# One sequence's mixer beside the other sequence's FFN, with H in DRAM and engine orders placed at build time

**Profile.** The page is one execution under the profiler, slowest core; times in us unless marked ns, Lnnn a source line. Parts: engine busy times, 40 slices in busy tenths (PEclk is TensorE's granted clock), DMA queues, the critical chain, the costliest instruction groups (busy, mean ns, idle before and its releaser), DMA issues.

```text
span 6070.3 us, 79110 instructions; the slowest of 8 cores (6048.4 to 6070.3 us)
## 1 busy us (share of the span) xinstructions
PE 5194.6 (86%) x26568; PEld 2546.0 (42%) x26568; DVE 2965.8 (49%) x5098; ACT 1555.7 (26%) x2797; POOL 101.5 (2%) x180
## 2 busy tenths in 40 slices
PE   4998777779989996799749996777799899967999
PEld 2554222235545543355325542222355455433554
DVE  2434677744343446433324346777543434474334
ACT  2112555521131122111121125555311311131111
POOL 0000000000000000000000000000000000000000
PEclk9999666689999998899879997666899999988999
DMA  5210200032121102211151102000321211012111
GB/s 120 35 22 7 30 12 6 6 63 42 32 42 22 32 15 39 42 29 25 43 132 22 35 7 30 12 6 6 63 42 27 40 29 32 15 39 39 25 32 56
DMA packets 60985, 205.27 MB, mean 34 GB/s; under 512 B 13984, under 2 KB 34784, under 8 KB 44464
## 3 DMA queue, kind: packets, MB, share of 16 engines
q0 software_dynamic: 40848, 167.85, 16.1%
q1 hardware_dynamic: 19744, 32.36, 1.6%
HBM read 342.80 MB, written 16.78 MB: 59 GB/s over the span
## 4 chain that ended last, share of the span: by engine, by line
PE 71%; DVE 13%; ACT 7%; issue 5%; DMA 2%; another core or an unknown queue 1%; DVEq 0%; ACTq 0%; POOL 0%; SPq 0%; POOLq 0%
PE ps L339 20%; PE ps L341 20%; PE ps L360 19%; PE ps L572 2%; DVE sb L293 2%; ACT sb L519 2%; PE ps L705 2%; DVE sb L363 2%; PE ps L285 2%; ACT sb L283 2%; DVE sb L665 1%; DVE sb L548 1%; DVE sb L516 1%; DVE sb L512 1%; DVE sb L509 1%
## 5 line engine op out<-in xcount | busy, mean ns | idle before, releaser
L346 DVE TENSOR_TENSOR sb<-sb,ps 128x384 bf16<-128x384 f32 (+2 forms) x880 | 512.3, 584 | 2025.5 <-ACT sb L344 1926.4
L360 PE MATMUL ps<-sb 128*128 128x384 bf16 (+2 forms) x7040 | 1341.7, 342 | 118.2 <-DVE sb L363 115.2
L339 PE MATMUL ps<-sb 128*128 128x384 bf16 (+2 forms) x7040 | 1393.6, 342 | 28.3 <-DVE sb L346 14.3
L341 PE MATMUL ps<-sb 128*128 128x384 bf16 (+2 forms) x7040 | 1378.4, 339 | 0.0
L344 ACT ACTIVATE sb<-ps 128x384 f32<-128x384 f32 (+2 forms) x880 | 452.4, 514 | 3110.7 <-PE ps L341 3108.7
L363 DVE SCALAR_TENSOR_TENSOR sb<-ps,sb 128x384 f32<-128x384 f32 (+2 forms) x1920 | 1070.2, 585 | 122.5 <-PE ps L360 39.5
L360 PEld LDWEIGHTS ps<-sb 128*128 128x128 bf16 x7040 | 670.5, 98 | 746.7 <-issue 260.9
L339 PEld LDWEIGHTS ps<-sb 128*128 128x128 bf16 x7040 | 692.9, 99 | 580.9 <-issue 52.0
L341 PEld LDWEIGHTS ps<-sb 128*128 128x128 bf16 x7040 | 691.0, 98 | 547.0 <-issue 11.0
L293 DVE SCALAR_TENSOR_TENSOR sb<-sb 128x384 bf16<-128x384 f32 (+2 forms) x480 | 273.8, 644 | 471.9 <-ACT sb L291 471.9
L283 ACT ACTIVATE sb<-sb 128x384 bf16<-128x384 f32 (+2 forms) x480 | 239.4, 540 | 657.8 <-PE ps L285 187.0
(11 more groups left out here) (68 smaller groups left out, 2154.3 us busy)
## 6 DMA issues: line engine op xcount, KB each, us to landing
sb<-wg POOLq DMA_DIRECT2D x40, 1024.0 KB, 10.1
sb<-wu POOLq DMA_DIRECT2D x40, 1024.0 KB, 16.5
sb<-wd POOLq DMA_DIRECT2D x40, 1024.0 KB, 22.0
outT<-sb SPq DMA_DIRECT2D x8, 1536.0 KB, 5.6
sb<-xT SPq DMA_DIRECT2D x4, 1536.0 KB, 49.4
sb<-bband SPq DMA_DIRECT2D x8, 768.0 KB, 4.3
sb<-xT POOLq DMA_DIRECT2D x4, 1536.0 KB, 8.4
sb<-wg POOLq DMA_DIRECT2D x8, 512.0 KB, 6.4
```

Source lines behind the costliest of these rows:

```text
L339: h.matmul(ps[:, 2 * p, :n], lhsT=slot_g[s][:, j, kc, :], rhs=XN[:, kc, t0:t0 + n], start=(kc == 0), stop=(kc == KC - 1))
L341: ins = h.matmul(ps[:, 2 * p + 1, :n], lhsT=slot_u[s][:, j, kc, :], rhs=XN[:, kc, t0:t0 + n], start=(kc == 0), stop=(kc == KC - 1))
L346: c.op("dve", lambda h, p=p, j=j: h.tensor_tensor(out=actb[ab][:, j, :n], in0=sgb[p][:, :n], in1=ps[:, 2 * p + 1, :n], op=ALU.mult), reads ...
L360: ins = h.matmul(ps[:, bk, :n], lhsT=slot_d[s][:, j, m * 128:(m + 1) * 128], rhs=actb[ab][:, j, :n], start=(j == 0), stop=(j == S - 1))
```

**Timings so far.**

| quantity | value |
|---|---|
| time before, median of 2 runs | 6197.49 us (6062.06 and 6332.91) |
| profiled execution: time, span of its slowest core | 6071.87 us, 6070.3 us |
| granted TensorE clock, mean, each die | 0.900 and 0.901 of full speed |
| busy: TensorE, VectorE, ScalarE, GpSimd | 86%, 49%, 26%, 2% |
| chain that ended last, by engine | TensorE 71%, VectorE 13%, ScalarE 7%, issue 5% |
| DMA | 205.27 MB in packets; 342.80 MB read from HBM |

**Computes.**

```python
def windowed_gqa_attention(h, w_qkv, q_gain, k_gain, sink, w_o):
    q, k, v = jnp.split(h @ w_qkv, [...], axis=-1)
    q = rms_norm(q.reshape(B, L, N_KV_HEADS, GQA_GROUP, HEAD_DIM), q_gain) * (HEAD_DIM ** -0.5)
    k = rms_norm(k.reshape(B, L, N_KV_HEADS, HEAD_DIM), k_gain)
    ...
    s_band = jnp.einsum('bnqkgd,bnckd->bnkgqc', qb, kb).astype(f32)
    s_meta = jnp.einsum('bnqkgd,bmkd->bnkgqm', qb, km).astype(f32)
    ...
    p = jax.nn.softmax(jnp.concatenate([s_meta, s_band, sink_col], axis=-1), axis=-1)[..., :-1].astype(h.dtype)
    o_r = (jnp.einsum('bnkgqm,bmkd->bnqkgd', p[..., :N_META], vm)
           + jnp.einsum('bnkgqc,bnckd->bnqkgd', p[..., N_META:], vb))
    ...
    return jnp.concatenate([o_m, o_r], axis=1) @ w_o

def multiscale_pool_mixer(h, w_in, w_group, scale, w_out):
    uf = (h @ w_in).astype(f32).reshape(B, L, N_POOL_GROUPS, POOL_GROUP_DIM)
    ...
    pooled = (mean - uf).astype(h.dtype)
    mixed = jnp.einsum('blgc,gcd->blgd', pooled, w_group).reshape(B, L, D_MODEL)
    return (mixed * scale) @ w_out

def reference(...):
    h = jnp.concatenate([meta, x], axis=1)
    for i in range(DEPTH):
        h = h + 0.5 * swiglu(rms_norm(h, ffn_norm[i, 0]), w_gate_up[i, 0], w_down[i, 0])
        hn = rms_norm(h, mixer_norm[i])
        if i % N_MIXERS == 0:
            h = h + windowed_gqa_attention(hn, ...)
        else:
            h = h + multiscale_pool_mixer(hn, ...)
        h = h + 0.5 * swiglu(rms_norm(h, ffn_norm[i, 1]), w_gate_up[i, 1], w_down[i, 1])
    return h[:, N_META:]
```

**Patch.** H moves to DRAM: each stage reads its input tokens from there and writes its output there. An FFN is done in two units of about half a sequence (1,040 and 1,024 tokens). A unit norms its tokens in pieces of 208 or 256 into one XN buffer, computes all 22 hidden blocks and keeps the activations in SBUF, then does the down projection over all 22 blocks at once in PSUM and adds H once. Weights are loaded per unit. Silu becomes Tanh with one more VectorE operation; the reciprocal roots become a power on GpSimd. Attention projects q, k and v with tokens on the partitions (128 at a time), transposes q and k back on TensorE and keeps q in DRAM; two key/value heads are scored per step; the softmax reciprocal goes to VectorE. In the pooling mixer the input and group weights are multiplied together once. Operations are recorded in threads (F for FFN matmuls and activations, N for its norms, M for mixers, W for weight loads, and so on), and a list scheduler places each engine's order at build time, by modelled durations.

The core of the diff (all lines of the old build_program are removed):

```diff
+PRIO = {"C": 0, "MW": 1, "ML": 1, "MS": 2, "M": 3, "N": 4, "NL": 5, "R": 6, "S": 7, "W": 8, "F": 9}
+SEMLAT = 0.15
...
+    def place(self):
...
+        while left:
+            best = None
+            for k in keys:
+                t = ready[k]
+                if t is None:
+                    t = ready[k] = start_of(k)
+                    if t is None:
+                        continue
+                s = max(t, free[k[0]])
+                key = (s, PRIO[k[1]])
+                if best is None or key < best[0]:
+                    best = (key, k, s)
+            (_, k, s) = best
...
+            pos[k] += 1
+            free[o.eng] = s + o.dur
+            if o.nbytes:
+                dma_free = max(dma_free, s + o.dur) + o.nbytes / 230e3
+                o.end = max(s + o.dur + 2.0, dma_free + 1.0)
+            else:
+                o.end = s + o.dur + (0.1 if o.eng == "pe" else 0.0)
+            o.done = True
+            order[o.eng].append(o)
+            ready[k] = start_of(k)
+            if pos[k] >= len(fifo[k]):
+                keys.remove(k)
+            left -= 1
...
+def t_pe(*ns):
+    return sum(n / 2400.0 + 0.003 for n in ns)
+def t_dve(n):
+    return 0.16 + n / 960.0
+def t_act(n):
+    return 0.2 + n / 1200.0
...
+U0 = [(0, 400), (400, 384), (784, 256)]
+U1 = [(1040, 512), (1552, 512)]
+U0L = [(16, 512), (528, 512)]
+def subtiles(tiles):
+    t0 = tiles[0][0]
+    n = sum(x for _, x in tiles)
+    s = 208 if n == 1040 else 256
+    return [(t0 + i, s) for i in range(0, n, s)]
...
+        NW = 5
...
+        def ffn_unit(s, f, tiles, src, dst):
+            t0 = tiles[0][0]
+            nt = sum(n for _, n in tiles)
+            subs = subtiles(tiles)
+            XV = XN[:, 0:KC * nt].rearrange("p (k t) -> p k t", k=KC)
...
+            for i, (a, n) in enumerate(subs):
+                Hv = HN[:, 0:KC * n].rearrange("p (k t) -> p k t", k=KC)
+                Sv = SQ[:, 0:KC * n].rearrange("p (k t) -> p k t", k=KC)
+                R.dma("sp", "NL", "hn", [(Hv, h_ap(src, s, a, a + n))], 128 * KC * n * 4, reads=h_bufs(src, s, a, a + n), writes=[BHN])
...
+                def mm(h, Sv=Sv, n=n):
+                    for k in range(KC):
+                        ins = h.matmul(ps[:, 3, :n], lhsT=ONE, rhs=Sv[:, k, :], start=(k == 0), stop=(k == KC - 1))
+                    return ins
+                R.op("pe", "N", mm, t_pe(*[n] * KC), reads=[BSQ, Bc], writes=[BPS[3]])
+                R.op("act", "N", lambda h, n=n: h.activation(out=RX[:, :n], in_=ps[:, 3, :n], func=AF.Identity, scale=1.0 / D, bias=epsc),
+                     t_act(n) + 0.1, reads=[BPS[3], Bc], writes=[BRX])
+                R.op("pool", "N", lambda h, n=n: h.tensor_tensor(out=RY[:, :n], in0=RX[:, :n], in1=nhalf.to_broadcast([128, n]), op=ALU.pow),
+                     0.5 + n * 0.01, reads=[BRX, Bc], writes=[BRY])
+                for k in range(KC):
+                    R.op("dve", "N", lambda h, k=k, a=a, n=n, Hv=Hv: h.scalar_tensor_tensor(
+                        out=XV[:, k, a - t0:a - t0 + n], in0=Hv[:, k, :], scalar=gains[:, f, k:k + 1], in1=RY[:, :n], op0=ALU.mult, op1=ALU.mult),
+                        t_dve(n), reads=[BHN, BRY, Bc], writes=[bx[i]], also=k > 0)
...
+            for j in range(NJ):
+                w = nxt("w", NW)
+                Wv = Wt[w][1][:, 0:2048].rearrange("p (g k c) -> p g k c", g=2, k=KC)
+                R.dma("pool", "W", "w%d" % w, [(Wt[w][1][:, 0:2048], wgu[f, :, j, :])], 128 * 2048 * 4, writes=[BW[w]])
+                for ti, (a, n) in enumerate(tiles):
+                    pg = nxt("gu", 2)
+                    for g in range(2):
+                        def mm(h, g=g, pg=pg, a=a, n=n, Wv=Wv):
+                            for k in range(KC):
+                                ins = h.matmul(ps[:, 2 * pg + g, :n], lhsT=Wv[:, g, k, :], rhs=XV[:, k, a - t0:a - t0 + n], start=(k == 0), stop=(k == KC - 1))
+                            return ins
+                        R.op("pe", "F", mm, t_pe(*[n] * KC), reads=[BW[w]] + xbufs(a, n), writes=[BPS[2 * pg + g]])
+                    t = nxt("t", NT)
+                    T = Tt[t][1]
+                    R.op("act", "F", lambda h, pg=pg, n=n, T=T: h.activation(out=T[:, :n], in_=ps[:, 2 * pg, :n], func=AF.Tanh, scale=0.5),
+                         t_act(n), reads=[BPS[2 * pg]], writes=[BT[t]])
+                    R.op("dve", "F", lambda h, pg=pg, n=n, T=T: h.scalar_tensor_tensor(out=T[:, :n], in0=T[:, :n], scalar=1.0, in1=ps[:, 2 * pg, :n], op0=ALU.add, op1=ALU.mult),
+                         t_dve(n), reads=[BT[t], BPS[2 * pg]], writes=[BT[t]])
+                    R.op("dve", "F", lambda h, pg=pg, n=n, T=T, j=j, a=a: h.tensor_tensor(out=AV[:, j, a - t0:a - t0 + n], in0=T[:, :n], in1=ps[:, 2 * pg + 1, :n], op=ALU.mult),
+                         t_dve(n), reads=[BT[t], BPS[2 * pg + 1]], writes=[ACB[kx][j][ti]])
...
+            hb = h_new(dst, s, t0, t0 + nt)
+            for m in range(KC):
+                w = nxt("w", NW)
+                Wv = Wt[w][1][:, 0:2816].rearrange("p (j c) -> p j c", j=NJ)
+                R.dma("pool", "W", "w%d" % w, [(Wt[w][1][:, 0:2816], wd[f, :, m, :])], 128 * 2816 * 4, writes=[BW[w]])
+                r = nxt("r", NR)
+                Rv = Rt[r][1][:, 0:nt]
+                R.dma("sp", "R", "rl%d" % r, [(Rv, h_ap(src, s, t0, t0 + nt)[:, m, :])], 128 * nt * 4, reads=h_bufs(src, s, t0, t0 + nt, m), writes=[BR[r]])
+                for ti, (a, n) in enumerate(tiles):
+                    bk = nxt("dn", 3)
+                    for half in range(2):
+                        def mm(h, half=half, bk=bk, a=a, n=n, Wv=Wv):
+                            for j in range(11 * half, 11 * half + 11):
+                                ins = h.matmul(ps[:, bk, :n], lhsT=Wv[:, j, :], rhs=AV[:, j, a - t0:a - t0 + n], start=(j == 0), stop=(j == NJ - 1))
+                            return ins
+                        R.op("pe", "F", mm, t_pe(*[n] * 11), reads=[BW[w]] + [ACB[kx][j][ti] for j in range(11 * half, 11 * half + 11)], writes=[BPS[bk]])
+                    R.op("dve", "F", lambda h, bk=bk, a=a, n=n, Rv=Rv: h.scalar_tensor_tensor(
+                        out=Rv[:, a - t0:a - t0 + n], in0=ps[:, bk, :n], scalar=0.25, in1=Rv[:, a - t0:a - t0 + n], op0=ALU.mult, op1=ALU.add),
+                        t_dve(n), reads=[BPS[bk], BR[r]], writes=[BR[r]], also=ti > 0)
+                if dst < 5:
+                    R.dma("sp", "S", "rs%d" % r, [(hd[dst][s][:, m, t0:t0 + nt], Rv)], 128 * nt * 4, reads=[BR[r]], writes=[hb[m]])
+                else:
+                    R.dma("sp", "S", "rs%d" % r, [(outT[s, :, m, t0 - NM:t0 - NM + nt], Rv)], 128 * nt * 4, reads=[BR[r]], writes=[hb[m]])
...
+        def attention(s, first):
...
+            def part1(b):
...
+                R.op("act", "M", lambda h: h.activation(out=sv, in_=Hb, func=AF.Square), t_act(8 * nk), reads=[BHQ], writes=[bsb])
+                R.op("dve", "M", lambda h: h.tensor_tensor(out=xv, in0=Hb, in1=gains[:, 4, :].rearrange("p (k o) -> p k o", o=1).to_broadcast([128, KC, nk]), op=ALU.mult),
+                     t_dve(8 * nk), reads=[BHQ, Bc], writes=[bxq])
...
+                for bk, W_, bw, c0 in ((6, WKV, BWKV, 0), (4, WQ, BWQ, 0), (5, WQ, BWQ, 512)):
+                    def mm(h, bk=bk, W_=W_, c0=c0):
+                        for k in range(KC):
+                            ins = h.matmul(ps[:nk, bk, :], lhsT=xv[:, k, :], rhs=W_[:, k, c0:c0 + 512], start=(k == 0), stop=(k == KC - 1))
                         return ins
+                    R.op("pe", "M", mm, t_pe(*[512] * 8), reads=[bxq, bw], writes=[BPS[bk]])
...
+            def pv(o):
...
+                R.op("dve", "M", lambda h: h.reciprocal(out=rd[:, :W], in_=rd[:, :W]), 0.16 + 8 * W / 960.0, reads=[brd], writes=[brd])
+                return ri
...
+        def ffn(s, f):
+            src = (-1, 1, 2, 4)[f]
+            dst = (0, 2, 3, 5)[f]
+            for tiles in ((U0L if f == 3 else U0), U1):
+                ffn_unit(s, f, tiles, src, dst)
+        ffn(0, 0)
+        ffn(1, 0)
+        attention(0, True)
+        ffn(0, 1)
+        ffn(0, 2)
+        attention(1, False)
+        ffn(1, 1)
+        poolmix(0)
+        ffn(1, 2)
+        ffn(0, 3)
+        poolmix(1)
+        ffn(1, 3)
```

More of the change, by code:

```diff
@@ L18, with __init__ @@
 EPS = 1e-6
[L19 to L30, removed]
+MASKED = -1.0e7
+SLOPES = [2.0 ** (-8.0 * (h + 1) / 16.0) for h in range(16)]
 class Buf:
-    __slots__ = ("name", "w", "r", "lo", "hi", "ov", "grp")
-    def __init__(self, name, lo=None, hi=None, grp=None):
+    __slots__ = ("name", "w", "prev", "r", "lo", "hi", "ov", "grp", "excl")
+    def __init__(self, name, lo=None, hi=None, grp=None, excl=False):
         self.name = name
-        self.w = None
-        self.r = {}
+        self.excl = excl
+        self.w = []
+        self.prev = set()
+        self.r = []
+        self.grp = grp
         self.lo = lo
@@ L41, in __init__ @@
         self.ov = []
```

(304 more changed lines are left out.)

1041 lines of the change are left out of this document (437 added, 604 removed).

**Estimate beforehand.** TensorE was taken to bound the kernel: 3,823 us FFN plus 855 us mixers and norms, 4,680 us; about 15 us at each of 16 boundaries and some 80 us for start and first attention gave 5,000 us, range 4,720 to 5,450.

**After the run.** The kernel now needs 32.8% more time.

The kernel takes 8312.48 us in the median of 11 runs (8035.23 to 8549.2) against 6242.91 us before (10 runs beside it). The ratio is 1.328, with a 95% interval of 1.323 to 1.334.

A forecast was written before the change was run, and what follows sets the result against it.

The forecast's parts named there:

- the allowance of 15 us per half-sequence boundary: At each of 16 boundaries, about 15 us added while four or five norm pieces refill one XN buffer during the down projection.
- The way to the other side: GpSimd's power or loads much slower than modelled: norm pieces over 35 us, TensorE waits 90 us per boundary, 6,350 us; slower 0.05.
- TensorE's sum: TensorE's matmul work: 3,823 us for the FFN's 21,120 matmuls plus 855 us for mixers and norms, 4,680 us.
- 320 (16 x 15 + 80): TensorE's waiting: about 15 us at each of 16 boundaries, some 80 us for the start and first attention.
- The clock stayed high: TensorE's clock, 0.69 in a mixer window before, should stay high as the other sequence's FFN work fills the gaps.
- the forecast of a third: Weights read twice as often: their share of the DMA engines' time grows from 16.1% to about a third of the span.
- the forecast of some 15%: H traffic to and from DRAM adds some 15% to the DMA engines' time, which still fits.

**Why the prediction was wrong.**

The forecast was 5,000 us, between 4,720 and 5,450, faster by over 2% with a chance of 0.92; the kernel took some 8,056 us and became 33% slower.

**The main cause.** The reciprocal root of each norm was moved to GpSimd as a power, and that instruction takes 41.1 us on 128x256 and 33.5 us on 128x208, 70 times, and 68.2 us ten times in the pooling mixer. With an addition in its place, everything else unchanged, the kernel took 5,030 us instead of some 8,056: the power accounts for 3,030 us, more than the whole loss of 1,990 us against the kernel before. With the root on ScalarE, where the old kernel had it, the new one took 5,094 us.

**The step that failed** was the allowance of 15 us per half-sequence boundary, on the ground that the norm's pieces fit beside the down projection. The forecast gave the power no price of its own, so the allowance rests on the code's formula, 3.06 us for 256 columns. The power was 13 times longer: at the first boundary between two halves, four in a row with the rest of their chain needed 238 us where the down projection has 82 us of work, and TensorE was idle 132 us. With the root on ScalarE it was idle 1.0 us at the same boundary, so that it was the price that failed and not the idea that cheap pieces fit beside the down projection. The trace before had no arithmetic on GpSimd, only DMA issues and a few small memsets, so nothing in it bore that price out; a chance of 0.05 for slower was far too small for an unmeasured instruction that each of 16 serial boundaries waits for four or five times.

**The way to the other side was named, with a size too small.** The forecast said that with pieces over 35 us TensorE would wait 90 us a boundary, about 6,350 us in all. (Its own terms give 6,200 us, 4,680 + 16 x 90 + 80, or 6,440 with the 90 on top of the 15.) The mechanism was right. The sum left out three things: the powers of one half mostly started 45 to 88 us apart, with loads, squares and multiplications between them; the pooling mixer has ten such operations of 68 us on its own chain, and TensorE stood idle 661 us before the matmuls that read that norm (4 us with the addition); and the fixed orders lose more than the chain alone. With the true durations given to the scheduler and the instructions unchanged the kernel took 7,569 us. So 487 us of the loss came from orders placed by durations that were too short: TensorE's wait for drains that stood behind a late norm fell from 855 to 27 us, but most of that came back as waits for the norm itself. The other 2,540 us stay with the power, in an order that knows its length: GpSimd's powers hold 32% of that kernel's chain. Some 170 us of them at most are the clock that fell in the gaps (TensorE was busy 4,811 us there and 4,643 with the addition). Whether a better order could hide more of the power was not tested.

**What held.** With the root on ScalarE the kernel took 5,094 us, near the forecast of 5,000 and inside its range. TensorE's sum was forecast at 4,680 us, 3,823 us of it for the FFN; it was busy 4,662 us, 2,554 + 1,270 = 3,824 us of it in the FFN (20,064 matmuls instead of 21,120, since the last FFN leaves out the meta tokens and so needs four wider tiles instead of five). TensorE was idle 430 us, where the forecast allowed 320 (16 x 15 + 80); 97 of them lie in the first 115 us. The clock stayed high once the gaps were gone: 0.97 in the mean, against 0.90 before. VectorE was busy 48%. The DMA engines were busy 56% of the span: 35.5% in the queue of the weight loads, near the forecast of a third, and 20.5% in the queue of H, above the forecast of some 15%. The traffic more than doubled, 807 MB read from HBM against 343 MB, and still TensorE was busy 92%; DMA holds 11% of the chain, against 2% before. So the rewrite with the norms' root on ScalarE is worth about 980 us against the kernel before, and one instruction turned that into a loss of 1,990 us. (The small power in attention, 3.7 us each, is still there and holds 2.3% of the chain, some 117 us.) How much of the 980 comes from the mixer beside the other sequence's FFN, and how much from the fewer drains and the other changes made with it, no run separates.

**What to carry to other kernels.**

An operation that is new to a kernel has no row in its trace, and a duration written in its scheduler is an assumption: price it by one measured instance before moving it onto a chain that is repeated at every stage. When orders are fixed at build time, a duration that is too short hurts twice, by its own latency and by the ready work that is queued behind it in order (here 2,540 and 487 us). When a busy engine drops to two thirds, look for the engine that newly appears in the chain of waits, and swap its instruction for a cheap one of the same form in the same place: that gives its whole cost in one run.

**What the hardware showed that was not expected.**

GpSimd's power on two float32 operands, here always with the exponent -0.5, costs some 0.43 us and 0.159 us per column (33.5 us for 208 columns, 41.1 for 256, 68.8 for 429, and 3.7 for 21), where the addition of the same operands costs 0.61 us for 256 columns: 68 times less. The same root as a logarithm and an exponential on ScalarE took 0.47 and 0.42 us for 256 columns; the loads of ScalarE's tables that some of these pieces need first took 1.28 us each.
